# A streaming encoder step on eight cores: the FFN weights loaded as whole row tiles

**Profile.** How to read it: one execution, slowest core, us unless ns; L and a number is a source line. 1 busy time by engine, 2 the same in 40 slices (tenths; PEclk the granted TensorE clock), 3 DMA queues, 4 the chain that set the end, 5 groups by cost and what they waited for, 6 DMA issues and landing times.

```text
span 957.8 us, 12370 instructions; the slowest of 8 cores (942.6 to 957.8 us)
## 1 busy us (share of the span) xinstructions
PE 876.5 (92%) x4954; PEld 611.5 (64%) x4954; DVE 613.8 (64%) x738; ACT 514.4 (54%) x689; POOL 247.8 (26%) x340
## 2 busy tenths in 40 slices
PE   5899999999999899989999999898988988989885
PEld 5799989777777666665567655555555554545553
DVE  3552225343384996708888877777777767777775
ACT  5442413443543424339685766666665656656564
POOL 0005803855497999910100000000000000000001
PEclk9899999999999999999999999999999999999998
DMA  9763431325522777489899999999999999999992
GB/s 235 127 92 46 68 66 51 102 69 111 107 63 54 119 140 139 111 272 298 220 327 313 302 312 319 311 315 318 316 317 312 317 310 308 313 310 312 308 326 100
DMA packets 110907, 204.85 MB, mean 214 GB/s; under 512 B 17021, under 2 KB 19281, under 8 KB 110002
## 3 DMA queue, kind: packets, MB, share of 16 engines
q1 hardware_dynamic: 107878, 199.86, 74.3%
q0 software_dynamic: 800, 3.09, 1.2%
q10 hardware_dynamic: 2172, 1.12, 0.5%
HBM read 202.21 MB, written 1.83 MB: 213 GB/s over the span
## 4 chain that ended last, share of the span: by engine, by line
PE 50%; DMA 28%; DVE 11%; ACT 5%; issue 4%; POOL 0%; POOLq 0%; SPq 0%; ACTq 0%; DVEq 0%
PE psum L709 22%; PE psum L681 12%; DMA raw<-in_w_up 9%; DMA raw<-in_w_gate 8%; DMA raw<-in_w_down 7%; DVE lo L1673 4%; PE psum L720 4%; ACT hi L1241 3%; PE psum L1185 3%; DVE lo L1660 3%; DMA c_old<-in_state_mlstm_c 2%; PE psum L733 2%; PE psum L803 1%; PE psum L792 1%; PE psum L815 1%
## 5 line engine op out<-in xcount | busy, mean ns | idle before, releaser
L1673 DVE TENSOR_TENSOR lo<-raw,hi 128x1024 fp32r<-128x1024 f32 x304 | 357.8, 1221 | 115.0 <-ACT hi L1241 114.8
L1241 ACT ACTIVATE hi<-raw 128x1024 fp32r<-128x1024 f32 x304 | 304.5, 1051 | 164.4 <-issue 107.3
L1660 DVE SCALAR_TENSOR_TENSOR lo<-raw,g_col,hi 128x512 fp32r<-128x512 f32 (+1 forms) x96 | 107.7, 1163 | 104.6 <-ACT hi L1225 59.1
L681 PE MATMUL psum<-hi,ht_hi 128*80 128x512 f32 x352 | 142.5, 405 | 26.8 <-DVE lo L1673 25.8
L709 PE MATMUL psum<-hi,xt_hi 128*128 128x512 f32 x320 | 134.1, 419 | 8.1 <-DVE lo L1660 8.1
L681 PE MATMUL psum<-lo,ht_hi 128*80 128x512 f32 x352 | 138.7, 394 | 0.0
L681 PE MATMUL psum<-hi,ht_lo 128*80 128x512 f32 x352 | 138.6, 394 | 0.0
L709 PE MATMUL psum<-lo,xt_hi 128*128 128x512 f32 x320 | 129.4, 404 | 0.0
L709 PE MATMUL psum<-hi,xt_lo 128*128 128x512 f32 x320 | 129.3, 404 | 0.0
L2280 POOL TENSOR_TENSOR xres<-xres,mix 80x512 f32<-80x512 f32 x3 | 4.2, 1404 | 428.5 <-DVE mix L2092 428.5
L681 PEld LDWEIGHTS psum<-hi,ht_hi 128*80 128x80 f32 x352 | 52.2, 148 | 77.6 <-DVE lo L1673 42.4
(11 more groups left out here) (392 smaller groups left out, 1142.7 us busy)
## 6 DMA issues: line engine op xcount, KB each, us to landing
raw<-in_w_gate SPq DMA_DIRECT2D x44, 1024.0 KB, 17.8
raw<-in_w_up SPq DMA_DIRECT2D x44, 1024.0 KB, 17.9
raw<-in_w_down SPq DMA_DIRECT2D x44, 1024.0 KB, 17.3
raw<-in_w_in SPq DMA_DIRECT2D x64, 512.0 KB, 5.9
raw<-in_w_out SPq DMA_DIRECT2D x16, 1024.0 KB, 19.6
xrow<-in_x_rows SPq DMA_DIRECT2D x4, 1024.0 KB, 12.1
raw<-in_w_glu SPq DMA_DIRECT2D x4, 1024.0 KB, 9.9
xres<-in_x_rows POOLq DMA_DIRECT2D x1, 640.0 KB, 10.7
```

The costliest lines, as they stand in the source:

```text
L681: m = pe.matmul(out, rows[rp][:, k0 + k, cols], w[wp][:, 512 * k:512 * (k + 1)], start=(first and k == 0 and wp == 0 and rp == 0), stop=(l ...
L1241: act.activation(hi_of(n)[:, half], raw_of(n)[:, half], ACT.Copy).then_inc(hi_ready, 1)
L1660: m = dve.scalar_tensor_tensor(out=lo_of(n)[:, cols], in0=raw_of(n)[:, cols], scalar=g_col[:, k:k + 1], in1=hi_of(n)[:, cols].bitcast(F32) ...
L1673: dve.tensor_tensor(lo_of(n)[:, half], raw_of(n)[:, half], hi_of(n)[:, half].bitcast(F32), ALU.subtract).then_inc(lo_ready, 1)
```

**Timings so far.**

| what | value |
| --- | --- |
| time, median of 3 runs | 954.32 us (953.28 to 955.75) |
| profiled execution, its span on the slowest core (core 3) | 957.8 us |
| its spans over the eight cores | 942.6 to 957.8 us |
| PE busy | 876.5 us (92%) |
| DVE, ACT busy | 613.8 us (64%), 514.4 us (54%) |
| moved by DMA on the core | 204.85 MB, mean 214 GB/s |
| chain that ended last, by engine | PE 50%, DMA 28%, DVE 11%, ACT 5%, issue 4% |

**Task.**

```python
def layer(x, conv_buf, c0, n0, m0, sr0, si0, p):
    hm = rmsnorm(x, p['g_pre_mix'])
    mix, st = token_mixers(hm, conv_buf, c0, n0, m0, sr0, si0, p)
    x = x + rmsnorm(mix, p['g_post_mix'])
    hf = rmsnorm(x, p['g_pre_ffn'])
    ff = (jax.nn.silu(hf @ p['w_gate']) * (hf @ p['w_up'])) @ p['w_down']
    x = x + rmsnorm(ff, p['g_post_ffn'])
    return x, st
```

**Change tried.** The FFN width is cut into blocks of 2048, 2048 and 1536 columns in place of 11 of 512. A gate or up unit is one row tile of 128 rows by the whole block (pieces of 8 KB, or 6 KB in the last block, whose 32 units are three quarters full), and a down unit is one tile of 128 rows by all 2048 columns. The last four down units stay as they were. There are 140 units in place of 132, with the same bytes. Gate uses banks 4 to 7; up uses banks 0 to 3 in block 0 and banks 4 to 7, after gate, in the blocks behind it. The turns come one group of 512 columns at a time between units, into five buffers in place of two. The update of the stream's memory matrix on VectorE (`stream_memory`) is moved ahead, in two halves.

```diff
-FB = 512
-NFB = DFF // FB
+FB = (2048, 2048, 1536)
+FCOL = (0, 2048, 4096)
+NFB = len(FB)
+HBUFS = 5
...
+FFN_ORDER = [("gate", 0), ("up", 0), ("gate", 1), ("up", 1), ("down", 0), ("gate", 2), ("up", 2), ("down", 1),
+             ("down", 2)]
+FFN_LAST = FFN_FIRST["down", 2] + 8
+UP_BANK = (0, 4, 4)
+for _g in range(4):
+    TURN_AFTER[FFN_FIRST["gate", 1] + 3 + _g] = _g
+    TURN_AFTER[FFN_FIRST["down", 0] + 1 + 4 * _g] = 4 + _g
+    if _g < 3:
+        TURN_AFTER[FFN_FIRST["down", 1] + 1 + 4 * _g] = 8 + _g
...
+        def tile_rows_of(w, row, col, width):
+            return w[row:row + P, col:col + width].rearrange("(k p) n -> p k n", p=P)
...
-                    if stage == "down":
-                        return rows_of(w_down, FB * b, 512 * j), 4
-                    return rows_of(w_gate if stage == "gate" else w_up, 4 * P * j, FB * b), 4
+            if n >= FFN_LAST:
+                return rows_of(w_down, DFF - 4 * P, 512 * (n - FFN_LAST)), 4
+            if stage == "down":
+                return tile_rows_of(w_down, FCOL[b] + P * k, 0, D), 1
+            return tile_rows_of(w_gate if stage == "gate" else w_up, P * k, FCOL[b], FB[b]), 1
...
+            def free_bank(stage, b, c):
+                if (stage, b) == ("gate", 0):
+                    if c % 2 == 0:
+                        pe.wait_ge(c_new, 2) if c else pe.wait_ge(cp_evac, 2)
+                elif stage == "gate":
+                    pe.wait_ge(sg_ready, c + 1) if b == 1 else pe.wait_ge(h_lo_ready, 4 + c + 1)
+                elif stage == "up" and b:
+                    pe.wait_ge(sg_ready, 4 * b + c + 1)
...
+                for c in range(width // 512):
+                    if c % 2 == 0:
+                        pe.wait_ge(lo_ready, 2 * n + c // 2 + 1)
+                    if k == 0:
+                        free_bank(stage, b, c)
+                    for wp, rp in PARTS:
+                        m = pe.matmul(psum[0:TO, bank + c, :], rows[rp], w[wp][:, 512 * c:512 * (c + 1)],
+                                      start=(k == 0 and wp == 0 and rp == 0 and (stage != "down" or b == 0)),
+                                      stop=(k == KT - 1 and wp == 1 and stage != "down"))
+                m.then_inc(unit_done, 1)
+                if n in TURN_AFTER:
+                    turn_hidden(TURN_AFTER[n])
...
+                if stage == "up" and k == 0:
+                    if b:
+                        act.wait_ge(h_turned, 4 * b)
+                    for c in range(FB[b] // 512):
+                        act.activation(sg[:, 512 * c:512 * (c + 1)], psum[0:TO, 4 + c, :], ACT.Silu
+                                       ).then_inc(sg_ready, 1)
```

More of the change, by code:

```diff
@@ L47 @@
 DFF = 5632
-FB = 512
-NFB = DFF // FB
+FB = (2048, 2048, 1536)
+FCOL = (0, 2048, 4096)
+NFB = len(FB)
+HGROUPS = DFF // 512
+HBUFS = 5
 EPS = 1e-6
@@ L55 @@
 U_GLU, U_OUT, U_FFN = 32, 36, 52
-N_UNITS = U_FFN + 12 * NFB
+N_UNITS = U_FFN + 2 * KT * NFB + DFF // P
 COL_V, COL_OG, COL_GATE, COL_U = QK, QK + DA, QK + 2 * DA, QK + 2 * DA + 2 * H
@@ L136, with turn_bank, down_end @@
 RQ = T - TQ
[L139 to L152, removed]
+FFN_ORDER = [("gate", 0), ("up", 0), ("gate", 1), ("up", 1), ("down", 0), ("gate", 2), ("up", 2), ("down", 1),
+             ("down", 2)]
+FFN_UNITS = [(stage, b, k) for stage, b in FFN_ORDER for k in range(FB[b] // P if stage == "down" else KT)]
+FFN_FIRST = {(stage, b): U_FFN + FFN_UNITS.index((stage, b, 0)) for stage, b in FFN_ORDER}
+FFN_LAST = FFN_FIRST["down", 2] + 8
+UP_BANK = (0, 4, 4)
+TURN_AFTER = {}
+for _g in range(4):
[3 more added lines that the diff above has]
+        TURN_AFTER[FFN_FIRST["down", 1] + 1 + 4 * _g] = 8 + _g
+def turn_bank(g):
+    return UP_BANK[g // 4] + g % 4
+def down_end(g):
+    return FFN_FIRST["down", g // 4] + 4 * (g % 4) + 4
 RAW3_SLOT, RAW3_BEFORE = {}, {}
@@ L347, in build @@
     ht_lo = at("ht_lo", [P, KT, TO], X2 + 5 * KB, F32R)
[L348 to L351, removed]
+    h_at = [X2 + 10 * KB, X2 + 11.25 * KB] + [M + (41.5 + 1.25 * s) * KB for s in range(2 * HBUFS - 2)]
+    h_hi = [at(f"h_hi{s}", [P, 4, TO], h_at[2 * s], F32R) for s in range(HBUFS)]
+    h_lo = [at(f"h_lo{s}", [P, 4, TO], h_at[2 * s + 1], F32R) for s in range(HBUFS)]
+    sg = at("sg", [TO, 2048], X2 + 24 * KB)
     def dram(name, shape):
@@ L449, in wide_rows_of, with halves @@
             return w[row:row + 2 * P, col:col + 1024].rearrange("(k p) n -> p k n", p=P)
+        def tile_rows_of(w, row, col, width):
+            return w[row:row + P, col:col + width].rearrange("(k p) n -> p k n", p=P)
+        def halves(n):
+            if n < U_FFN or FFN_UNITS[n - U_FFN][0] == "down":
+                return HALVES
+            return HALVES[0], slice(1024, FB[FFN_UNITS[n - U_FFN][1]])
         def qk_block(j):
@@ L472, in unit_source @@
                 return rows_of(w_out, 4 * P * j, 512 * OUT_ORDER[i]), 4
-            for (stage, b), first in FFN_FIRST.items():
-                if first <= n < first + 4:
-                    j = n - first
-                    if stage == "down":
-                        return rows_of(w_down, FB * b, 512 * j), 4
-                    return rows_of(w_gate if stage == "gate" else w_up, 4 * P * j, FB * b), 4
+            stage, b, k = FFN_UNITS[n - U_FFN]
+            if n >= FFN_LAST:
[3 more added lines that the diff above has]
+            return tile_rows_of(w_gate if stage == "gate" else w_up, P * k, FCOL[b], FB[b]), 1
         def as_unit(t, k):
@@ L588, in load @@
                     sp.wait_ge(unit_done, RAW3_BEFORE[n] + 1)
-                sp.dma_start(as_unit(raw_of(n), k), src).then_inc(raw_loaded(n), 16)
+                sp.dma_start(raw_of(n)[:, 0:halves(n)[1].stop].rearrange("p (k n) -> p k n", k=k), src
+                             ).then_inc(raw_loaded(n), 16)
             def small(dst, src):
@@ L1162, in _ @@
                     m.then_inc(ht_turned, 1)
[L1165 to L1199, removed]
@@ new lines, in turn_hidden @@
+            def turn_hidden(g):
+                pe.wait_ge(h_ready, g + 1)
+                for k in range(4):
+                    m = pe.transpose(psum[:, turn_bank(g), TO * k:TO * (k + 1)],
+                                     sg[:, 512 * (g % 4) + P * k:512 * (g % 4) + P * (k + 1)], ident[0:TO, 0:TO])
+                m.then_inc(h_turned, 1)
+            def free_bank(stage, b, c):
[6 more added lines that the diff above has]
+                    pe.wait_ge(sg_ready, 4 * b + c + 1)
@@ new lines, in _ @@
+            for n in range(U_FFN, FFN_LAST):
+                stage, b, k = FFN_UNITS[n - U_FFN]
+                w = parts_of(n)
+                if stage == "down":
+                    pe.wait_ge(h_lo_ready, 4 * b + k // 4 + 1)
+                    bank, width = 0, D
+                    rows = [(h_hi, h_lo)[rp][(4 * b + k // 4) % HBUFS][:, k % 4, :] for rp in range(2)]
+                else:
+                    if b == 0:
+                        pe.wait_ge(ht_lo_ready, 4 if stage == "up" else k // 4 + 1)
+                    bank, width = 4 if stage == "gate" else UP_BANK[b], FB[b]
+                    rows = [x[:, k, :] for x in (ht_hi, ht_lo)]
+                for c in range(width // 512):
[10 more added lines that the diff above has]
+                    turn_hidden(TURN_AFTER[n])
@@ new lines, in _ @@
+            pe.wait_ge(h_lo_ready, HGROUPS)
+            for n in range(FFN_LAST, N_UNITS):
+                w = parts_of(n)
+                for k in range(4):
+                    if k % 2 == 0:
+                        pe.wait_ge(lo_ready, 2 * n + k // 2 + 1)
+                    for wp, rp in PARTS:
+                        m = pe.matmul(psum[0:TO, n - FFN_LAST, :], (h_hi, h_lo)[rp][(HGROUPS - 1) % HBUFS][:, k, :],
+                                      w[wp][:, 512 * k:512 * (k + 1)], start=False, stop=(k == 3 and wp == 1))
+                m.then_inc(unit_done, 1)
@@ L1239, in hi @@
                     act.wait_ge(unit_done, n - HI3 + 1)
-                for half in HALVES:
+                for half in halves(n):
                     act.activation(hi_of(n)[:, half], raw_of(n)[:, half], ACT.Copy).then_inc(hi_ready, 1)
@@ L1609, in _ @@
                                ACT.Copy).then_inc(ht_hi_ready, 1)
[L1612 to L1634, removed]
@@ new lines, in _ @@
+            for n in range(U_FFN, N_UNITS):
+                stage, b, k = FFN_UNITS[n - U_FFN]
+                act.wait_ge(unit_done, n)
+                if stage == "up" and k == 0:
[4 more added lines that the diff above has]
+                                       ).then_inc(sg_ready, 1)
+                if n + 2 < N_UNITS:
+                    hi(n + 2)
+                if n - 1 in TURN_AFTER:
+                    g = TURN_AFTER[n - 1]
+                    act.wait_ge(h_turned, g + 1)
+                    if g == 0:
+                        act.wait_ge(out_stored, 16 * OUT_SMALL)
+                    if g >= HBUFS:
+                        act.wait_ge(unit_done, down_end(g - HBUFS))
```

(41 more changed lines are left out.)

**Predicted.** The prediction took the FFN's loads to bound the kernel: 954.3 us, less 13 for a faster load rate, plus 2 for silu waits, about 943 us. Range 922 to 962 us in 8 of 10 cases.

**Effect.** Change in run time: -3.0%.

| | before | after |
| --- | --- | --- |
| time, median of 4 runs | 954.93 us (953.28 to 955.75) | 925.59 us (925.39 to 926.74) |
| span of the slowest core, profiled | 957.8 us | 923.7 us |
| DMA packets on that core | 110907 | 62908 |
| DMA rate, mean over the eight cores, 540 to 880 us | 315 GB/s | 340 GB/s |

The changed kernel takes 0.9699 of the time of before (95% interval 0.9679 to 0.9718), 29.3 us less. The spans of the two profiled executions differ by more, 34.1 us. Readings of one trace against the other make the gain look that much larger.

What follows compares the result with a forecast made beforehand.

Steps and rivals of the forecast that it cites:

- The loads set the pace in the FFN, not TensorE: FFN: 132 units, 138.4 MB, take 442 us to load at 313 GB/s, against 348 us for 1584 matmuls at 220 ns.
- Longer pieces cost the engines a little less; estimated gain in rate 3%, to 323 GB/s, worth 13 us: FFN loads: 8 and 6 KB pieces in place of 2 KB raise the rate 3%, to 323 GB/s, 13 us off.
- The silus on the shared banks and the bunching on ScalarE add 2 us: Start of up, blocks two and three: TensorE waits for silus, up to four precede ScalarE's next split; mostly hidden, 2 us shows.
- The tail behind the last load stays: End of the kernel: the idle part of the last 28 us, behind the last load, stays.
- The way to the other side: long pieces come no faster than the 8 KB rows of x did, 974 us: FFN loads: 282 GB/s would add 49 us; part of that, 300 GB/s, adds 19 us, giving 974 us; slower given 0.23.

**Why the prediction was right in direction and wrong in size.**

The prediction was 943 us, 11 us less than before; 925.59 us was measured, 29.3 us less.

- *The loads set the pace in the FFN, not TensorE.* Right. Before the change the DMA engines were busy throughout at 313 to 314 GB/s from 600 us on, while TensorE did 370 matmuls in 100 us, 270 ns each, against 220 ns where it found units waiting. When the loads of the old schedule alone were made long, with its blocks, turns and banks left, the time fell to 0.9693 of before, all that the whole change brought (0.9699).
- *Longer pieces cost the engines a little less; estimated gain in rate 3%, to 323 GB/s, worth 13 us.* This is the step that failed: the direction was right, the gain in rate was put at less than half of what it was. In the two traces the rate rose from 313 to 340 GB/s, by 8.6%, worth 35 us over 138.4 MB, and the loads of one and the same core ended 36.7 us earlier. But the profiled execution of the kernel before was about 5 us slower than its timed ones. On one and the same chip pieces of 2 KB gave 314 GB/s and pieces of 8 KB, with the blocks, turns and banks of before, 337: 7.3% more, 441 us of loads against 411, 30 us less, and the time fell by 29 us, from 961.35 to 932.58. So the rate rose by 7 to 8% where 3% was forecast, and the term is 30 us in place of 13. The 3% wasn't worked out from any row. The two rows beside it were windows of another kind, a start of the kernel with 8 KB rows at 282 GB/s, and 20 us at 341 GB/s just after 20 us at 273. Neither was a price for the length of a piece.
- *The silus on the shared banks and the bunching on ScalarE add 2 us.* The waits are real, but the time doesn't show them. In the kernel after, the waits that TensorE spent on them were these (us in total, times, longest us; 640 to 900 us on the slowest core):

```profile
PE psum L1226 <- ACT sg L1661: 4.8, 2, 2.8
```

  Two waits, 4.8 us together, while the loads went on at 340 GB/s. With pieces of 2 KB put back under the new schedule the kernel took 0.9991 of the time of before, so the schedule itself costs nothing within 0.3%. The 2 us of the forecast would be 0.2%, too little for these runs to confirm or rule out; that term is not where the miss lies.
- *The tail behind the last load stays.* Right to within 1 us: 19.4 us before and 18.5 us after on one core.
- *The way to the other side: long pieces come no faster than the 8 KB rows of x did, 974 us.* It didn't happen: pieces of 8 KB came at 337 to 340 GB/s. So it wasn't their length that held the rows of x to 282 GB/s at the start of the kernel; what did, no run here shows.

The main cause of the 29 us is the length of the pieces: with them alone made long in the kernel before, the time fell to 0.9693 of before; with them alone made short again in the changed kernel, it went back to 0.9991. The mean rate over the eight cores from 540 to 880 us went with the piece:

| longest piece of a load | rate | one engine's time for it | kernel before on that chip | ratio to before |
| --- | --- | --- | --- | --- |
| 1 KB | 293 GB/s | 56 ns | 954.00 us | 1.0391 (1.0369 to 1.0414) |
| 2 KB, neighbours in memory | 319 GB/s | 103 ns | 954.00 us | 1.0028 (1.0012 to 1.0045) |
| 2 KB | 314 GB/s | 104 ns | 961.35 us | 0.9991 (0.997 to 1.0013) |
| 4 KB | 327 GB/s | 200 ns | 961.35 us | 0.9858 (0.9814 to 0.9901) |
| 8 KB, schedule of before | 337 GB/s | 389 ns | 961.35 us | 0.9693 (0.9661 to 0.9724) |
| 8 KB (the change) | 340 GB/s | 385 ns | 954.93 us | 0.9699 (0.9679 to 0.9718) |

The third column is the piece's bytes times 16 engines over the rate. In the rows of 4 KB and of the change the last block has pieces three quarters as long, so those two rates are slightly too low for their lengths. The runs were made on chips on which the kernel before took 961.35 us or 954 to 955 us. Where it took 961.35 us, the time for a piece grows from 2 to 8 KB by 285 ns, 47 to 48 ns for each KB, and that leaves 9 to 10 ns at a length of nothing. Where it took 954 to 955 us, the time grows from 1 to 8 KB by 329 ns, 47 ns for each KB, and 9 ns are left. This is an extra cost for each piece. The FFN has 67,584 pieces of 2 KB before the change and 19,456 after; 48,128 fewer, over 16 engines, at 9 to 9.5 ns each are 27 to 29 us, by this estimate all or nearly all of the 29.

Two other causes were ruled out. Loads in flight: with the changed kernel held to five loads at a time the mean rate was 337 GB/s and the ratio 0.9677. Distance in memory between the pieces: with 2 KB pieces taken 4 KB apart in place of many rows apart the ratio was 1.0028, no gain.

That the cost goes with the number of pieces is shown. That it is a fixed time of the engine is not, and the trace of the kernel before speaks against the engines as the only limit. Toward the end the loads of core 0 were over while core 1 still had loads to come, in the same 2 KB pieces. These are core 1, between 540 and 880 us and then at its end, and core 0 in the same two windows:

```profile
core 1: us, PE busy (x) PEld busy (x) DVE busy (x) ACT busy (x) POOL busy (x), PEclk, DMA share, GB/s
540.00:880.00 340.00, 308.07 (x1284) 180.62 (x1282) 251.33 (x225) 213.89 (x224) 0.00 (x0) 1.00 1.00 317
925.00:935.00 10.00, 8.59 (x39) 5.16 (x38) 8.25 (x10) 7.03 (x9) 0.00 (x0) 1.00 1.02 382
```

```profile
core 0: us, PE busy (x) PEld busy (x) DVE busy (x) ACT busy (x) POOL busy (x), PEclk, DMA share, GB/s
540.00:880.00 340.00, 311.20 (x1306) 184.71 (x1305) 255.95 (x229) 217.48 (x228) 0.00 (x0) 1.00 1.00 316
925.00:935.00 10.00, 7.89 (x34) 4.59 (x32) 5.66 (x8) 7.32 (x15) 0.00 (x0) 1.00 0.02 8
```

With its neighbour silent core 1 loaded at 382 GB/s in place of 317, 86 ns for a piece of 2 KB in place of 103. These 17 ns are more than the 9 to 10 ns for each piece, and the DMA share read 1.02. Cores 3 and 5 did the same once the loads of cores 2 and 4 were over or nearly so (362 and 387 GB/s from 930 to 935 us), while core 3 stayed at 306 GB/s from 925 to 930 us, when cores 0, 4 and 7 were over or nearly over but its neighbour core 2 still loaded. So cores 0 and 1, 2 and 3, 4 and 5 slow each other down, and the line of 9 to 10 ns and 47 ns for each KB holds for both of a pair loading at once. Every kernel here ends on 2 KB pieces, so no trace shows what long pieces bring to a core whose neighbour is silent.

The page on DMA in the Trainium skill ("DMA: Bandwidth & Descriptors", section "Why small descriptors are slow (HBM only)") names a fixed overhead for each packet in the engine as one reason why short ones are slow; the packets of the trace, one for each piece, and the rates above agree with a cost for each packet in kind, up to lengths of 8 KB. The HBM page ("HBM Reference", section "Specifications (TRN2)") puts a core's share at about 358 GB/s when both cores of a pair stream. No run here passed a mean of 340 GB/s over all cores in that stretch; core 1 with its neighbour silent went above the share, at 382 GB/s. Whether the 9 to 10 ns for each piece are spent in the engine, in what feeds the engine or in what a pair of cores shares, stays open; they were told apart only from depth and from distance.

**What to carry to other kernels.**

When a stage is bound by loads, look at the length of its contiguous pieces even if the DMA share reads 1.00, since engines that read as busy were 7 to 8% short of what they gave with longer pieces. A price for it is had from two or three lengths of piece in an otherwise unchanged kernel (data in the wrong place will do): here time per piece against bytes came out close to a line, and its height at zero, times the number of pieces saved, over 16 engines, is an estimate of the gain. All cores must load as they do in the real kernel, and the rates must be compared on one chip, since the kernel before alone took 954.00 us on one and 961.35 us on another, a quarter of this gain. The recut of the work that makes long pieces usable cost nothing that the time shows here, where the ring of loads covered its waits.

**What the runs showed of the hardware that was not expected.**

The engines read as fully busy at 314, 327 and 340 GB/s alike, and at 382 GB/s on a core whose neighbour was silent, so their busy share is time under way and not a share of a ceiling. What a core gets depends on its neighbour in the pair: 2 KB pieces came at 317 GB/s with both loading and at 382 with one. The longer the pieces, the later a load of 1 MB landed after its issue and the more loads were in flight, with the same ring of buffers: 14.1 to 14.5 us with 1 KB, 17.3 to 18.2 with 2 KB, 23.0 to 23.9 with 4 KB, 26.7 to 33.6 with 8 KB. The depth was worth nothing that the time shows: with landings cut to 15.3 to 16.2 us the mean rate was 337 GB/s and the ratio 0.9677. With 2 KB pieces taken near each other, cores 0 and 1, a pair, came to 330 and 310 GB/s from 700 to 800 us where the kernel before had 316 on each, so a pair can share its loads out unevenly; why, no run here tells.
